# A hybrid decoder layer on eight cores: the merge split in two around the next pass's convolution, the last recurrence gates kept, merged state products, and 25 instead of 30 dense places per round in the third pass

### What does this kernel compute?

```python
def _layer(x, ...):
    xn = _rmsnorm(x, norm_g)
    (h, b_gate, c_gate, g_conv, p_shift, g_rwkv, q_mem, g_mem,
     m_conv, m_rwkv, m_mem) = jnp.split(xn @ w_in, _in_split_points(), axis=-1)
    y_conv = b_gate * conv3(c_gate * h) * silu(g_conv)
    y_rwkv = rwkv7(token_shift(p_shift)) * silu(g_rwkv)     # 16 heads, state 64 x 64
    y_mem = softmax_attention(q_mem, mem_k, mem_v) * silu(g_mem)
    merged = (sigmoid(m_conv) * (y_conv @ w_branch[0])
              + sigmoid(m_rwkv) * (y_rwkv @ w_branch[1])
              + sigmoid(m_mem) * (y_mem @ w_branch[2]))
    return x + merged @ w_out, conv_new, shift_new, wkv_new   # d_model 1024
# one recurrence step:
    sa = einsum('bhvk,bhk->bhv', S, kk)
    S = S * w - sa * (kk * a) + v * k
    o = einsum('bhvk,bhk->bhv', S, r)
```

### Which lines change?

1. `merge(p)` becomes `merge_cm(p)` (convolution and memory parts, put right behind the pass's own memory work) and `merge_r(p)` (recurrence part, still behind the pass's last round). Seven of the eight convolution blocks of pass p+1 stand between them. The partial sum is kept in float32 (`K.P`).
2. In the last pass the tanh of the recurrence gates is computed and kept (`rg`, `K.Tr`) before the recurrence ends; only the branch products (`rb`) stand behind it. They get a weight layout of their own. The sample's merge is split alike and its output moves into the last pass.
3. The state step `U` multiplies by all 128 columns of `WT` and waits for `WT` once per unit; the order of the early products is changed.
4. In the third pass the plan uses 25 (`SPARE`) of the 30 places (`OPEN`) of a round.
5. The sample's shift rows are transposed in the dense stream (`fs`) instead of at the end. The token-shift buffers `mb` are cut to one block each.

```diff
+SPARE = [z for z in OPEN if z not in (11.1, 11.2, stage_at(0) + 0.97, stage_at(1) + 0.97, chain_at(1) + 0.45)]
...
-        for z in OPEN + ([19.6, 20.6, 21.4, 22.2, 23.0] if u.sample else []):
+        for z in (SPARE if u.p == PS else OPEN) + ([19.6, 20.6, 21.4, 22.2, 23.0] if u.sample else []):
             yield u.at + z
...
-    def merge(self, p):
+    def merge_cm(self, p):
+        for ct in range(8):
+            for i in (0, 2):
+                for x in "gb":
+                    self.main(("mg", p, ct, i, x), 4)
+            if p == NP - 1:
+                self.main(("mgS", ct, "cm"), 4)
+
+    def merge_r(self, p):
         ready = UNITS[LAST[p]].at + 20.0 + 18.0 if p < NP - 1 else T_END + 18.0
         while self.z < ready:
             self.z = next(self.places)
+        for q in range(7 if p == PS else 0):
+            self.main(("fs", q), 1)
         for ct in range(8):
-            for i in (0, 2, 1):
-                for x in "gb":
-                    self.main(("mg", p, ct, i, x), 4)
+            if p == NP - 1:
+                self.main(("rb", ct), 4)
+                continue
+            for x in "gb":
+                self.main(("mg", p, ct, 1, x), 4)
             if p == PS:
-                for x in "gb":
-                    self.main(("mgS", ct, x), 3)
+                self.main(("mgS", ct, "r"), 2)
...
+        self.merge_cm(0)
         for p in range(1, NP):
-            self.merge(p - 1)
-            self.out(p - 1)
+            for j in range(7):
+                self.conv(p, j)
+            self.merge_r(p - 1)
+            self.out(p - 1, 4)
...
             for h in range(4):
-                self.conv_mem(p, h)
+                self.mem(p, h, "q0 q1 g0 g1 s0 s1 den o0 o1")
+            self.conv(p, 7)
+            self.merge_cm(p)
...
-        self.merge(NP - 1)
-        self.out(NP - 1)
+        for ct in range(8):
+            self.main(("rg", ct), 4)
+        self.out("S", 1)
+        self.merge_r(NP - 1)
+        self.out(NP - 1, 4)
...
+        open_ = E.mm_open
...
-                mm(S0[HS(x), G * 128 + 64 * h:G * 128 + 64 * h + 64], K.XZY[HS(x), 2 * h + G, 64:128], K.LV[HS(x), 2 * h + G, :], h == 0, False)
-            if c == 1:
-                E.wait_ge(S["act_sc"], (g, "wt", 1))
-            for h in range(2):
-                mm(MB[c % 2][HS(h), cc], K.tok[rows, G, 2, HS(h)], K.tok[rows, G, 3, HS(h)], True, False)
+                open_(S0[HS(x), G * 128 + 64 * h:G * 128 + 64 * h + 64], K.XZY[HS(x), 2 * h + G, 64:128], K.LV[HS(x), 2 * h + G, :], h == 0, False)
+            if x == 0:
+                early_m(c)
...
             for h in range(2):
                 mm(O[HS(h), cc], K.tok[HS(x), G, 3, HS(h)], K.SBK[HS(x), h, G, 192:256], True, False)
+            if x == 1:
+                early_m(c)
...
-            E.wait_ge(S["act_sc"], (g, "wt", x))
+            if c == 0:
+                E.wait_ge(S["act_sc"], (g, "wt", 1))
...
-            mm(S0[HS(x), G * 128:G * 128 + 128], K.WT[:, G, x, :], M0[:, :], False, True).then_inc(S["pe_sc"].up((g, "U", c)), 1)
+            open_(S0[:, G * 128:G * 128 + 128], K.WT[:, G, :, :].rearrange("p x t -> p (x t)"), M0[:, :], False, True).then_inc(S["pe_sc"].up((g, "U", c)), 1)
...
+    def last_r(key):
+        z, (x, ct) = PLAN.at[key], key
+        w, p = (x, ct // 2), NP - 1
+        yield z[0]
+        o = bank(key)
+        wt = weights(w)
+        if x == "rb":
+            E.wait_ge(S["pool_po"], (LAST[p], "y"))
+        src, c = K.xnT[p % 2] if x == "rg" else K.yR[p % 2], 128 * (ct % 2)
```

More of the change, by code:

```diff
@@ L63, in _build_wall @@
     out += [_tile_w(w_mem_kv[:, q * 256:(q + 1) * 256]) for q in range(8)]
+    out += [pair(cols(O_MR, 2 * q), cols(O_MR, 2 * q + 1)) for q in range(4)]
+    out += [_tile_w(w_branch[1][:, q * 256:(q + 1) * 256]) for q in range(4)]
     assert len(out) == NWALL
@@ L185, in mm, with mm_open @@
         return self.put(self.e.matmul(out, lhsT, rhs, start=start, stop=stop))
+    def mm_open(self, out, lhsT, rhs, start, stop):
+        return self.put(self.e.matmul(out, lhsT, rhs, start=start, stop=stop, skip_group_check=True))
     def tr(self, out, in_, ident):
@@ L371, in needs @@
         if k == "mgS":
-            return [("mg", PS, key[1], i) for i in range(3)]
+            return [("mg", PS, key[1], 1)] if key[2] == "r" else [("mg", NP - 1, key[1], i) for i in (0, 2)]
+        if k == "rg" or k == "rb":
+            return [(k, key[1] // 2)]
         if k == "out":
-            return [("out", key[1], 2 * key[3] + a) for a in range(2)] if key[1] != "S" else [("out", PS, 2 * key[3] + a) for a in range(2)]
+            return [("out", key[1], 2 * key[3] + a) for a in range(2)]
         return []
@@ L455, in merge, with out @@
             self.z = next(self.places)
+        for q in range(7 if p == PS else 0):
+            self.main(("fs", q), 1)
         for ct in range(8):
[L457 to L459 removed]
+            if p == NP - 1:
[3 more added lines that the diff above has]
+                self.main(("mg", p, ct, 1, x), 4)
             if p == PS:
[L461 to L465 removed]
+                self.main(("mgS", ct, "r"), 2)
+    def out(self, pp, n):
         stop = self.z + 1.4
@@ L468, in out @@
             self.z = next(self.places)
-        for pp, li in tiles:
+        for li in range(n):
             key = ("out", pp, li)
@@ L541, in wall @@
             return W_MRG + 3 * w[2] + w[3]
+        if w[0] == "rg":
+            return W_RG + w[1]
+        if w[0] == "rb":
+            return W_RB + w[1]
         return W_OUT + w[2]
@@ L819, in merge_sample @@
             E.wait_ge(S["pool_sa"], (NB - 1, "y"))
[L820 to L824, removed]
-            for kc in range(8):
[L826 to L830, removed]
+        srcs = [(1, K.yRS)] if part == "r" else [(0, K.yCS), (2, K.yMS)]
@@ new lines, in merge_sample @@
+        n, ws = len(srcs), PLAN.needs(key)
+        for q in range(2 * n):
+            if q > 0:
+                yield z[q]
+            x, a = divmod(q, n)
+            wt = weights(ws[a])
+            src = srcs[a][1] if x else K.xnS
+            for kc in range(8):
+                ins = mm(o[:, q * 128:q * 128 + 128], wt[:, kc, 128 * x:128 * x + 128], src[:, kc, :], kc == 0, kc == 7)
+        ins.then_inc(S["pe_mg"].up(("S", ct, part)), 1)
+        for w in ws:
+            spent(w, "pe_mg", ("S", ct, part))
@@ new lines, in last_r @@
+    def last_r(key):
[7 more added lines that the diff above has]
+        src, c = K.xnT[p % 2] if x == "rg" else K.yR[p % 2], 128 * (ct % 2)
+        for kc in range(8):
+            if kc % 2 == 0 and kc > 0:
+                yield z[kc // 2]
+            ins = mm(o[:, :], wt[:, kc, c:c + 128], src[:, kc, :], kc == 0, kc == 7)
+        ins.then_inc(S["pe_mg"].up(key), 1)
+        if ct % 2 == 1:
+            spent(w, "pe_mg", key)
@@ L832, in out, with shift_rows @@
+    def shift_rows(key):
+        q = key[1]
+        yield PLAN.at[key][0]
+        o = bank(key)
+        E.wait_ge(S["act_pr"], (LAST[PS], "raw"))
+        E.wait_ge(S["act_lora"], ("raw", "S"))
+        for ti in range(4 * q, min(4 * q + 4, 25)):
+            ins = tr(o[0:NB, (ti % 4) * 128:(ti % 4 + 1) * 128], K.pls[:, ti, :], K.ident[:])
+        ins.then_inc(S["pe_end"].up(("sh", q)), 1)
     def out(key):
         z, (p, li, hf) = PLAN.at[key], key[1:]
-        pw = PS if p == "S" else p
@@ L843, in out @@
                     yield z[2 * a + kc // 4]
+                if p != "S":
+                    E.wait_ge(S["pool_mg"], (p, kc))
                 ins = mm(o[:, a * 256:a * 256 + 256], src[:, kc, li * 128:li * 128 + 128], wt[:, kc, :], kc == 0, kc == 7)
         ins.then_inc(S["pe_out"].up((p, li, hf)), 1)
-        if (p == "S") or (p != PS and li == 3):
+        if p == "S" or li == 3:
             for a in range(2):
-                spent(("out", pw, 2 * hf + a), "pe_out", (p, li, hf))
+                spent(("out", p, 2 * hf + a), "pe_out", (p, li, hf))
     def setup():
@@ L1000, in early, with early_m @@
                 mm(O[HS(h), cc], K.tok[HS(x), G, 3, HS(h)], K.SBK[HS(x), h, G, 192:256], True, False)
+            if x == 1:
+                early_m(c)
+        def early_m(c):
+            G, x = divmod(c, 2)
+            rows = slice(0, 64) if x == 0 else slice(0, 128)
+            for h in range(2):
+                mm(MB[c % 2][HS(h), c * 64:c * 64 + 64], K.tok[rows, G, 2, HS(h)], K.tok[rows, G, 3, HS(h)], True, False)
         E.wait_ge(S["act_sc"], (g, "lv"))
@@ L1130, in final @@
             ins.then_inc(S["pe_end"].up(("cs", hf)), 1)
[L1131 to L1137, removed]
     KIND = {"nrm": norm, "lora": lora, "kt": mem_kt, "nat": mem_nat, "mm": mem, "mmS": mem_sample, "sa": attend,
-            "mg": merge, "mgS": merge_sample, "out": out}
+            "mg": merge, "mgS": merge_sample, "rg": last_r, "rb": last_r, "fs": shift_rows, "out": out}
     E.wait_ge(S["dve_set"], "identb")
@@ L1248, in conv @@
                 E.wait_ge(S["dve_cv"], ("u", K.cvo[t - 1]))
```

(117 more changed lines are left out.)

135 lines of the change are left out of this document (74 added, 61 removed).

### What did one profiled run look like?

The page is one execution under the profiler, slowest core; times in us unless marked ns, Lnnn a source line. Parts: engine busy times, 40 slices in busy tenths (PEclk is TensorE's granted clock), DMA queues, the critical chain, the costliest instruction groups (busy, mean ns, idle before and its releaser), DMA issues.

```text
span 2408.2 us, 56025 instructions; the slowest of 8 cores (2389.6 to 2408.2 us)
## 1 busy us (share of the span) xinstructions
PE 2005.8 (83%) x21481; PEld 1153.4 (48%) x21707; DVE 1394.9 (58%) x3486; ACT 1234.3 (51%) x3109; POOL 825.2 (34%) x1534
## 2 busy tenths in 40 slices
PE   2787788887899978888999788777779999888898
PEld 1454444664544534444545444354545555544344
DVE  2564565556556556667666756566655655666532
ACT  2455455666655545555445544455545555555312
POOL 1332233442333323334443333342323333233332
PEclk9999799776899979999999889976659999899999
DMA  7358235992355364544656645332123433445585
GB/s 158 53 94 160 48 61 92 148 150 37 63 88 90 57 142 78 84 76 76 123 89 115 137 70 84 68 58 36 29 70 58 85 71 72 106 84 80 88 162 116
DMA packets 99438, 214.04 MB, mean 89 GB/s; under 512 B 43081, under 2 KB 45282, under 8 KB 99142
## 3 DMA queue, kind: packets, MB, share of 16 engines
q0 software_dynamic: 49744, 165.96, 41.7%
q1 hardware_dynamic: 49430, 44.49, 7.2%
HBM read 360.50 MB, written 15.86 MB: 156 GB/s over the span
## 4 chain that ended last, share of the span: by engine, by line
PE 60%; DVE 15%; ACT 12%; issue 7%; DMA 3%; POOL 2%; DVEq 0%; ACTq 0%; SPq 0%; POOLq 0%
PE ps L185 57%; PE ps L188 4%; ACT L191 3%; DVE s_dense L208 2%; DVE s_M L201 2%; ACT s_dense L191 2%; ACT s_XZY L194 1%; DVE s_xt L208 1%; DVE s_XZY L205 1%; DVE s_R L205 1%; ACT s_xnb L191 1%; DVE s_SBK L205 1%; ACT s_rn L191 1%; DMA s_R<-ck 1%; ACT s_m L191 1%
## 5 line engine op out<-in xcount | busy, mean ns | idle before, releaser
L185 PE MATMUL ps<-s_xnT,s_ring 128*128 128x512 bf16 (+1 forms) x4218 | 924.2, 355 | 68.2 <-DVE s_dense L208 29.7
L185 PEld LDWEIGHTS ps<-s_xnT,s_ring 128*128 128x128 bf16 x4384 | 402.6, 104 | 297.6 <-issue 69.7
L224 POOL DMA_DIRECT2D s_ring<-wall x284 | 164.2, 579 | 670.8 <-PE ps L185 643.4
L194 ACT CAST s_XZY<-ps 128x256 bf16<-128x256 f32 (+2 forms) x816 | 257.4, 336 | 240.5 <-PE ps L185 236.7
L191 ACT ACT_TABLE_LOAD x153 | 196.3, 1283 | 172.0 <-PE ps L185 148.4
L205 DVE TENSOR_TENSOR s_XZY<-ps,s_XZY 128x128 bf16<-128x128 f32 (+1 forms) x672 | 176.9, 285 | 131.9 <-ACT s_XZY L194 99.0
L185 PE MATMUL ps<-s_XZY 64*64 64x64 bf16 (+1 forms) x4704 | 186.7, 212 | 54.9 <-DVE s_XZY L205 41.7
L191 ACT ACTIVATE s_dense<-ps 128x512 f32<-128x512 f32 (+1 forms) x208 | 120.4, 582 | 211.4 <-PE ps L185 199.7
L208 DVE SCALAR_TENSOR_TENSOR s_dense<-s_dense,ps 128x512 f32<-128x512 f32 (+2 forms) x176 | 116.4, 662 | 174.5 <-PE ps L185 87.7
L185 PEld LDWEIGHTS ps<-s_XZY 64*64 64x64 bf16 x4704 | 132.3, 112 | 176.5 <-DVE s_XZY L205 128.1
L214 DVE CAST s_U<-ps 64x128 bf16<-64x128 f32 x272 | 76.7, 284 | 124.4 <-PE ps L185 121.8
(11 more groups left out here) (248 smaller groups left out, 4278.2 us busy)
## 6 DMA issues: line engine op xcount, KB each, us to landing
s_ring<-wall POOLq DMA_DIRECT2D x284, 512.0 KB, 6.5
s_xt<-xall SPq DMA_DIRECT2D x34, 512.0 KB, 9.0
y<-s_xt SPq DMA_DIRECT2D x17, 512.0 KB, 3.5
s_R<-ck POOLq DMA_DIRECT2D x16, 512.0 KB, 9.0
s_R<-cv POOLq DMA_DIRECT2D x8, 512.0 KB, 9.4
s_dense<-rdd SPq DMA_DIRECT2D x16, 256.0 KB, 5.0
s_dense<-cv POOLq DMA_DIRECT2D x8, 512.0 KB, 10.4
s_R<-swkv SPq DMA_DIRECT2D x16, 256.0 KB, 7.3
```

The source lines that it names most:

```text
L185: return self.put(self.e.matmul(out, lhsT, rhs, start=start, stop=stop))
L194: return self.put(self.e.copy(out=out, in_=in_))
L224: return self.e.dma_start(out=out, in_=in_)
```

### How fast was the old version?

| | |
|---|---|
| median of 3 runs | 2406.9 us |
| the three | 2399.83, 2406.9, 2538.06 us |
| profiled execution, its own time | 2409.22 us |
| its span, slowest core (0); all cores | 2408.2 us; 2389.6 to 2408.2 us |
| mean granted TensorE clock by core | 0.889 to 0.899 |
| TensorE busy | 2005.8 us (83%) |
| VectorE / ScalarE / GpSimd busy | 1394.9 / 1234.3 / 825.2 us |
| chain that ended last, by engine | PE 60%, DVE 15%, ACT 12%, issue 7%, DMA 3% |

### What was predicted before the run?

It took the recurrence's rounds to set the time, and TensorE alone in the tail. 2407 - 70 (tail) + 40 (first two passes) + 10 (third) - 6 (state steps) = 2381, perhaps 5 less for clock: 2376 us, range 2335 to 2408.

### Faster or slower?

Faster: a run takes 1.4% less time than it did.

The changed kernel takes 2371.8 us (median of 4 runs, 2370.6 to 2373.3) against 2407.9 us of the kernel before (the profiled run included). One of those four runs before (2538.1 us) was a slow one, as some executions of each of these kernels are; the fast three have a median of 2406.9 us, and only fast runs go into the ratios. The ratio is 0.9861, 95% interval 0.9842 to 0.9881: 1.4% or about 35 us faster. The prediction said 2376 us. Experiments are compared by their ratio to the kernel before, measured beside it on the same chip.

A forecast was written before the change was run, and what follows sets the result against it.

The forecast's parts named there:

- The tail: Behind the last unit, where TensorE alone sets the time: 160 places leave at 0.44 us each, -70 us, 146 to about 76.
- a term the prediction had called small: The sample's shift rows leave the end of the kernel; called small, with no size given.
- The payback: Rounds that get filled: five of the first two passes from about 22 to 30 us, +40; third pass about +10.
- The price of a filled place: In recurrence rounds: a filled dense place adds about 0.25 us, though its two matmuls take 0.44 us in the tail.
- The smaller load of the other rounds of that pass: Third pass: 24 rounds carry five places less in about 15 of them, 19 us plus waits, against +35 for filling.
- The last pass: Rounds of the last pass: as full as before, so 0 us.
- The state step: Short state steps take a wait out of each of 64 rounds; 0.1 us each allowed, -6 us.
- 25 places instead of 30: Third pass: five places less in about 15 rounds save 75 x 0.25 = 19 us, and the waits that crowd there.
- The way to the other side: Filled rounds: each place costs its full 0.44 us, some 195 places 86 us against 70, about 2425 us; no separate chance given.

### Why was the prediction right in its total and wrong in its two largest terms?

**The main cause of the gain** is the split of the merge: dense work left the stretch behind the last unit of the recurrence, where nothing else runs, for rounds that had been idle. Behind the last state step the kernel before took 146.6 us with 670 matmuls, the changed one 48.7 us with 223: 98 us for 447 matmuls, 0.22 us each. In the eight rounds of the third pass that had been idle, 1731 matmuls in 184.5 us became 2128 in 228.5 us: 44 us for 397 matmuls, 0.11 us each. (Matmuls are counted by their weight loads, as some matmul records are missing from the trace before.) That difference in price is the gain. With the split undone for the first three passes, and all else of the change kept, the kernel took 61 us more (ratio to the kernel before 1.0115 instead of 0.9861), and 139 us stood behind the last state step again. The prediction had this mechanism: idle rounds are the cheap place, the stretch at the end the dear one. That its total came within 5 us is luck, as the two terms below missed by 28 and 20 us in opposite directions.

**The tail was mis-sized.** The prediction counted 160 places (two matmuls each) that leave the tail and took 70 us off; 98 us went. It had taken the 224 places of the last merge and output for all that stood behind the last unit, as the description of the kernel before does. By the old plan 46 more places, the rest of the last pass's convolution and memory, stood there (TensorE was busy with them for 20.2 of the 23.7 us from the last state step at 2261.3 us to the merge at 2285), and the new plan has 64 in all: 206 places, 206 x 0.44 = 90 us. The other 8 us are 25 transposes of the sample's shift rows (3.9 us) that left the tail, a term the prediction had called small, and 4 us less idle time of TensorE (18.7 to 14.7 us).

**The payback was mis-sized as well, the other way.** The prediction let the rounds grow by 39 us in sum; the last state step comes 59 us later (2261.3 to 2320.6). The price of a filled place was right: 0.25 us was said, 0.21 to 0.22 was measured (19.5 us for 185 more matmuls around the first merge, 44 us for 397 ahead of the third). The count was wrong. The prediction had four idle rounds ahead of the first merge, one ahead of the second and five of the nine ahead of the third filled, ten in all. By the two plans it is three, one and eight of the nine: twelve. The eight of the third pass grew by 44 us instead of the 35 that five were to cost. The smaller load of the other rounds of that pass gave back 9.5 us, where the prediction had allowed 25 (19, and the waits). The third pass thus cost 34.5 us instead of 10. The stretch around the first merge cost 19.5 us where four rounds at 8 us had been expected; the rest of the first two passes cost 7 us, and the one round ahead of the second merge is inside the 9.5 us.

**The last pass** was said to cost nothing. It cost 15 us in 15 rounds, with 44 matmuls more in them (4485 before, 4529 after), and its last round gave 16.7 us back: the dense work ends before it, so it holds 254 instead of 335 matmuls. The 15 us are too many for 44 matmuls, and the loss stands in one place. Two stretches of it, of four and of six rounds, the same rounds of the recurrence in both kernels, first before (core 0), then changed (core 5; busy times of PE, PEld, DVE, ACT, POOL, clock, DMA share, GB/s):

```profile
1910.90:2024.10 113.20, 105.50 (x1255) 61.64 (x1272) 67.16 (x181) 65.25 (x166) 43.08 (x79) 0.98 0.42 76
2024.10:2218.00 193.90, 162.16 (x1772) 93.19 (x1790) 120.67 (x299) 103.18 (x269) 64.94 (x118) 0.92 0.48 91
```

```profile
1968.30:2114.60 146.30, 121.44 (x1173) 60.84 (x1172) 81.71 (x202) 74.02 (x189) 45.56 (x82) 0.85 0.52 95
2114.60:2293.70 179.10, 160.14 (x1905) 91.68 (x1904) 99.58 (x270) 99.93 (x259) 64.80 (x129) 0.98 0.45 75
```

The four rounds grew by 33 us (30.5 in the mean of eight cores) with fewer matmuls in them, at a granted clock of 0.85 instead of 0.98; the six behind them shrank by 15. By the plan these four hold all of the pass's memory work in one block, where the kernel before had merge, and spread memory and convolution over the rounds behind and the tail.

**The state step** was allowed 6 us. The new step alone, in the kernel before, changed nothing (ratio 1.0005, 0.9982 to 1.0027). With the old step put back into the changed kernel the ratio was 0.9895 (0.9826 to 0.9964), not distinguishable from 0.9861; the point is 8 us, the mean span of the eight cores 14 us longer. What the step is worth in the new plan stays open.

**25 places instead of 30** were rightly said to relieve crowded rounds. With 30 places in each round of the third pass the kernel took 12.5 us more (ratio 0.9913). The twenty rounds that became fuller took 42 us more, and the four that became empty gave back 25. The last five places of a round thus cost more than the first ones (0.21 against 0.14 us for a matmul).

**The kept gates** are a small part: with the last gate products computed behind the last unit instead, the tail was 11 us longer and the rounds before it 6 us shorter; the ratio (0.9897) puts the whole at 9 us.

The way to the other side, full price of 0.44 us for every moved place, did not come. Where dense matmuls stand between them, those of the recurrence took less time each: in the eight idle rounds the granted clock was 0.66, in the filled ones 0.95, and 80 transposes and products of the sample's state took 263 instead of 350 ns each. TensorE's idle time in these rounds fell from 43.7 to 29.8 us.

The parts do not add up to the whole. 61 us for the split, 12.5 for the 25 places and 9 for the gates are more than 35, since each was taken out with the others in place. With no split, 25 places stretch the work over the eight rounds (205.0 us against 184.5 of the kernel before) and nothing comes back for it. In that kernel, too, the 15 rounds of the last pass took 15 us more than before (463.3 against 448.5), with 148 matmuls fewer (4337 against 4485). What in them costs that was not isolated. The state step is not it: in the rounds that grew the kernel before with the new step took 112.6 us, as without it (112.8), and the changed kernel with the old step 144.2 (143.3 with the new one; means of eight cores). Both kernels with the slower last pass work its memory branch in one block instead of in turn with convolution, and in the changed one the time is lost in the rounds of that block; no run put the old order back, so this is a guess. Nor was the split alone put into the kernel before, so its gain without the other parts is not known.

### What carries over to other kernels?

Price the same matmul by where it stands: alone in the tail it cost 0.22 us here, between the steps of a serial chain that leaves TensorE partly idle 0.11 us (granted clock 0.66 before it was filled, 0.95 after). Before summing such a move, count the work on both sides from the plan itself (what really stands behind the last step, how many gaps stay empty), since that count, not the price, was what missed most. Then spread the moved work evenly: filling every gap of the third pass to the brim and leaving its last ones empty cost 12.5 us.

### What did the runs show of the hardware that was not expected?

- Taking 192 matmuls of 512 columns out of five rounds of the first merge gave 11.4 us there in the mean of eight cores (9.4 us in their spans), not the 42 us that they take alone: the granted clock fell from 0.93 to 0.74 with them, and matmuls that stayed took longer, as 360 of the recurrence with 225 instead of 204 ns each.
- Where dense matmuls stand alone, 49 of 512 columns took 10.74 us, 219 ns each, with their weight loads hidden (in the 104 us of merge and output before, TensorE was busy 97.3 us and the weight loads ran 47.6 us beside it). The Trainium skill, "TensorE: Matmul & The Clock Gate", section "Back-to-back issue gap", puts a sustained stream of weight loads and 512-column matmuls at about 131 ns, and an isolated one at about 216 ns; this trace agrees with the second figure and not with the first.
- The Trainium skill, "Perfetto Trace Analysis", section "Optimization Strategy", says that a kernel with several regimes may gain if they are interleaved as well as improved each by itself. The trace agrees: 98 us left the tail, 59 came back in the rounds, on the slowest cores.
- A state product over 128 instead of 64 stationary columns was not slower (median 229 against 243 ns); with nothing else changed the wait for its operand took the gain (34.1 against 22.8 us).
